# Moving GpSimd's products of w_o with the gate behind VectorE's last SiLU products

### What does this kernel compute?

```python
def _mixer_out(parts, att, conv_w, w_out_conv, w_out_mla, w_o):
    xc, bc, cc, gc, _, _, _, gm, g_conv, g_mla = parts
    y_conv = (jax.nn.silu(gc) * bc * _short_conv(cc * xc, conv_w)) @ w_out_conv
    y_mla = (jax.nn.silu(gm) * att.reshape(att.shape[:2] + (D_MLA,))) @ w_out_mla
    merged = jax.nn.sigmoid(g_conv) * y_conv + jax.nn.sigmoid(g_mla) * y_mla
    return merged @ w_o

    y_x = _mixer_out(px, att_x, conv_w, w_out_conv, w_out_mla, w_o)
    x_new = _layer_norm(DEEPNORM_ALPHA * x + gate_x[:, None, :] * y_x, ln_g, ln_b)
```

### Which lines change?

The wait of GpSimd ahead of its first product of w_o goes from 30 to 54 counts of `s_d1d`. VectorE has added 22 counts when its convolution work is done, 30 after 8 of the `ycv` products, 38 after all 16, and 54 after the 16 `attT` products. Nothing else is different.

```diff
@@ -993,7 +993,7 @@
             pool.wait_ge(s_wst[at % 3], 16 * (at // 3 + 1))
             if i == 24:
                 pool.wait_ge(s_gbc, 2)
-                pool.wait_ge(s_d1d, 30)
+                pool.wait_ge(s_d1d, 54)
             if i < 24:
                 pool.tensor_copy(out=resident(i), in_=wst[at % 3][:]).then_inc(s_wcp, 1)
             else:
```

### Where does the old version spend its time?

One profiled execution on the slowest core, in us unless ns is written; L12 is line 12 of the kernel. 1 busy time (PEld: TensorE's weight loads), 2 busy tenths in 40 slices (PEclk: granted clock), 3 DMA queues, 4 the chain that ended last, 5 costly groups with the idle time before them and its releaser, 6 DMA issues.

```text
span 732.4 us, 17506 instructions; the slowest of 8 cores (727.7 to 732.4 us)
## 1 busy us (share of the span) xinstructions
PE 672.3 (92%) x6747; PEld 301.0 (41%) x6747; DVE 343.0 (47%) x430; ACT 422.9 (58%) x514; POOL 149.3 (20%) x119
## 2 busy tenths in 40 slices
PE   3558879999999999999999999998999999999993
PEld 0123324444444444444443444443444444444441
DVE  0044552444362323243512656587435655655668
ACT  1137489999999999999997224423222222232233
POOL 1025620100000000001000443474002232232232
PEclk9989999999999999999999999999999999999997
DMA  8999931320300100001010577765001212212224
GB/s 239 337 327 286 262 102 51 126 60 11 124 31 2 32 2 4 3 2 59 4 31 2 167 235 219 247 187 162 20 1 58 87 59 87 79 66 87 68 76 172
DMA packets 21297, 76.39 MB, mean 104 GB/s; under 512 B 2401, under 2 KB 4961, under 8 KB 19042
## 3 DMA queue, kind: packets, MB, share of 16 engines
q1 hardware_dynamic: 21218, 75.28, 32.7%
HBM read 64.52 MB, written 8.39 MB: 100 GB/s over the span
## 4 chain that ended last, share of the span: by engine, by line
PE 55%; ACT 23%; DMA 8%; issue 7%; DVE 5%; SPq 1%; POOL 1%; ACTq 0%; DVEq 0%; POOLq 0%
ACT pt L778 23%; PE pb L1201 14%; PE pb L962 11%; PE pb L1210 8%; PE pb L803 6%; PE pb L1234 6%; PE pb L819 5%; DMA xst<-ctx_t 4%; DMA kT<-krot 2%; PE pb L573 2%; DMA xst<-x_t 2%; PE pb L840 2%; DVE attT L1074 1%; DVE st L1271 1%; DVE rr L1267 1%
## 5 line engine op out<-in xcount | busy, mean ns | idle before, releaser
L778 ACT ACTIVATE pt<-pb 128x1024 bf16<-128x1024 f32 x288 | 280.2, 1021 | 8.3 <-PE pb L803 2.0
L803 PE MATMUL pb<-qT,kT 128*32 128x512 bf16 x2304 | 179.2, 380 | 7.4 <-ACT pt L778 5.0
L1201 PE MATMUL pb<-hxT,wgt 128*128 128x512 bf16 x512 | 115.6, 379 | 0.0
L962 PE MATMUL pb<-hxT,wbf 128*128 128x512 bf16 x448 | 96.9, 379 | 0.0
L819 PE MATMUL pb<-pt,vals 128*32 128x512 bf16 x1152 | 90.8, 379 | 0.0
L803 PEld LDWEIGHTS pb<-qT,kT 128*32 128x32 bf16 x2304 | 51.2, 94 | 93.0 <-issue 89.2
L1168 ACT ACTIVATE sgc<-pb 128x512 f32<-128x512 f32 x32 | 19.1, 597 | 101.4 <-PE pb L1201 100.0
L1201 PEld LDWEIGHTS pb<-hxT,wgt 128*128 128x128 bf16 x512 | 50.1, 98 | 60.4
L281 POOL CAST wbf<-wst 128x1024 bf16<-128x1024 f32 x11 | 11.4, 1043 | 270.8 <-PE pb L840 231.2
L962 PEld LDWEIGHTS pb<-hxT,wbf 128*128 128x128 bf16 x448 | 43.8, 98 | 53.1 <-issue 0.4
L840 PE MATMUL pb<-hxT,wbf 128*32 128x512 bf16 x768 | 59.9, 379 | 0.3
(11 more groups left out here) (117 smaller groups left out, 710.0 us busy)
## 6 DMA issues: line engine op xcount, KB each, us to landing
wst<-w_blk SPq DMA_DIRECT2D x40, 512.0 KB, 5.2
wa<-w_ada SPq DMA_DIRECT2D x8, 1024.0 KB, 16.9
xst<-x_t SPq DMA_DIRECT2D x8, 1024.0 KB, 14.0
wst<-x SPq DMA_DIRECT2D x16, 512.0 KB, 3.6
out<-rr SPq DMA_DIRECT2D x15, 512.0 KB, 2.8
wst<-w_ada SPq DMA_DIRECT2D x8, 512.0 KB, 4.6
wst<-w_o SPq DMA_DIRECT2D x8, 512.0 KB, 3.8
kT<-krot SPq DMA_DIRECT2D x8, 256.0 KB, 8.1
```

The costliest lines, as they stand in the source:

```text
L778: act.activation(out=pt[i % 4][:], in_=Sps[i % 2][:], func=AF.Exp, scale=SM_SCALE).then_inc(s_exp, 1)
L803: ins = pe.matmul(Sps[i % 2][m:m + 32, j * 512:(j + 1) * 512], lhsT=kT[:, h0 + j, kt * 128 + m:kt * 128 + m + 32], rhs=qT[:, qc % 2, h0 + ...
L962: ins = pe.matmul(out, lhsT=wbf[k % 5][:, kc * 128:(kc + 1) * 128], rhs=hxT[:, kc, n * 512:(n + 1) * 512], start=(kc == 0), stop=(kc == 7))
L1201: ins = pe.matmul(gbank(m, t), lhsT=wgt[:, 2 * i + t, kc * 128:(kc + 1) * 128], rhs=hxT[:, kc, n * 512:(n + 1) * 512], start=(kc == 0), st ...
```

### What were the times without the change?

| what | value |
|---|---|
| time, median of 3 runs | 733.27 us |
| runs | 753.9, 731.5, 733.27 us |
| the profiled execution | 733.44 us, span 732.4 us on its slowest core (core 4) |
| spans of the 8 cores | 727.7 to 732.4 us |
| TensorE busy | 672.3 us, 92% |
| ScalarE busy | 422.9 us, 58% |
| VectorE busy | 343.0 us, 47% |
| GpSimd busy | 149.3 us, 20% |

### What happened to the run time?

The edit hardly moved the run time (-0.3%).

| | before | after |
|---|---|---|
| time, median of 12 runs each | 733.49 us | 730.92 us |
| ratio, 95% interval | | 0.997 [0.996, 0.998] |
| profiled execution, span of its slowest core | 732.4 us (core 4) | 729.8 us (core 7) |
| TensorE idle at its first branch matmul, the 8 cores | 0.66 to 3.00 us | no idle time on any core |

A forecast was written before the change was run, and what follows sets the result against it. TensorE was taken to bound the gate and output stages but for one gap; removing 3.00 us idle and 1.48 us of lowered clock saves 4.5 us, giving 728.8 us, range 726.0 to 732.5 us.

The forecast's parts named there:

- Where it acts, and which way: Ahead of TensorE's first branch matmuls: the 3.00 us gap goes, as the last attT product ends near 496 us.
- The lockstep of the two engines: VectorE's last nine attT products alternate with GpSimd's eight products, 2.51 us each against 0.69 us without a GpSimd neighbour.
- The sum "3.00 + 1.48 = 4.5 us": At the branch matmuls: 3.00 us of TensorE idle time plus 1.48 us from a lowered clock, both saved.
- The gain is carried to the end: Output stage: TensorE is busy 40.00 of 40 us, so the whole 4.5 us gain reaches the end.
- The way to the other side: VectorE's three merges per unit each wait out a 2.7 us GpSimd product, stalling TensorE 6 us or more; about 735 us.
- The forecast of four units: In the output stage, merges would be delayed 8.1 us a unit for four units.

### Why was the prediction right in the mechanism and wrong in the size?

The main cause of the gain: in the kernel before, VectorE's attT products, which read two SBUF tiles, take turns with GpSimd's w_o products, 2.76 us a pair in place of 0.69 us, and so TensorE, out of other work, stood idle for 0.66 to 3.00 us until the last attT product was done. After the change no core shows that idle time. The gain was 2.2 us and not the 4.5 us forecast because 4.5 us was the loss of one core alone, the slowest; the other seven had lost 0.82 to 1.69 us each. With the attT products' SiLU read from PSUM, and the GpSimd products left where they were, the kernel took 0.9973 [0.9963, 0.9984] of the time before, as with the change (0.997 [0.996, 0.998]).

Where it acts, and which way: right. TensorE's idle time ahead of its first branch matmuls was forecast to vanish and did; the last attT product was forecast near 496 us and ended at 497.8 us, on a core whose TensorE reached the output stage's gate projections 1.9 us later than the core forecast from.

The lockstep of the two engines, by which the last attT product came too late: right, and shown from three more sides. With the GpSimd products replaced by casts of 1.04 us, which leaves the gate out, the time was 0.9977 [0.9966, 0.9987] of before. With their start held back only until eight attT products were left, all eight collided, TensorE stood idle for 3.4 us on every core, and the time was 1.0047 [1.0034, 1.0060] of before. With four left the collision ended just before TensorE needed the result, and the time was 0.9971 [0.9959, 0.9982].

The Trainium skill's page "SBUF — State Buffer", section "SBUF: two separate sides", states that a VectorE instruction with two SBUF inputs and a GpSimd instruction that reads SBUF contend for a shared port pair, which the one that starts first gets for its whole instruction. The runs agree in kind: 2.76 us a pair with two SBUF inputs, and with one the attT products keep their 0.69 us. But two instructions that shut each other out for their whole length would take 2.35 + 0.69 = 3.04 us a pair; the 2.76 us measured are 0.28 us less, and no run here shows which part of them overlaps.

The sum "3.00 + 1.48 = 4.5 us", an idle time and what a lowered clock cost behind it, taken off the kernel's time: this is the step that failed. Together the terms were right for the core they were read from, core 4, whose loss was 4.48 us. (Of the 1.48 us some 0.16 us is not the clock's: cores that kept the full clock also took 3.61 us in place of 3.45 us for the 16 branch matmuls behind an idle time.) But the page shows the slowest core, and that core was the slowest because it had lost most: on the other seven the loss was 0.82 to 1.69 us, with no lowered clock. The metric is the slowest of eight cores. Core 4 without its loss would have ended at 727.9 us, and the kernel's time then passes to the next, core 3, with 731.3 us, which itself loses only 1.69 us: 729.6 us. So the gain to expect of that execution was 732.4 - 729.6 = 2.8 us, where the profiled executions differ by 2.6 us and the medians by 2.2 us. The waits of the other seven cores, in the same trace, show it. That is one execution, but others bear it out: in 20 executions of the kernel before on another chip the slowest core ended only 0.1 to 2.6 us behind the next, and there the mean span of a core fell by 1.5 to 1.6 us with each of the three edits that removed the idle time (casts, the SiLU in PSUM, and the start held back until four attT products were left).

The gain is carried to the end: right. TensorE is busy for 40.00 of 40 us in the window from 520 to 560 us after the change too, and the chain goes from the gate matmuls into the branch matmuls without a break. From the third unit to the end of the program every core takes 223.3 to 223.7 us, before and after.

The way to the other side, that GpSimd's products would now hold up all three merges of a unit by 2.7 us each: it did not come. Only one of the three is held, the addition that reads two SBUF tiles, for 1.91, 1.47 and 2.85 us in the first three units; the two that read a PSUM bank take 0.67 to 0.69 us beside the same products. A unit's merges then need at most 0.69 + 0.69 + 2.85 = 4.2 us of the 5.2 us that TensorE takes for it, and TensorE's rows show no idle time up to 560 us on any core. The forecast of four units was also too many by its own count, as eight products, three to a unit, last for not quite three. The move costs nothing: the products end at 517.8 us, and w_o is first read at 547.9 us.

### What carries over to other kernels?

A page of the slowest core is a selected case: before a wait on it is subtracted from the kernel's time, read the same wait on all cores, subtract each core's own loss and take the slowest of what remains. Where VectorE and GpSimd both read SBUF in long instructions, count the pairs that meet and compare their sum with the slack of the engine that waits; a start in between can be worse than an early or a late one. The collision can be ended, or kept short enough to cost nothing, by moving the GpSimd work, by giving GpSimd a shorter instruction, or by giving the VectorE instruction an input in PSUM, and here all three brought about the same 0.2 to 0.3%.

### What did the runs show of the hardware that was not expected?

The clock after a gap was uneven. With the GpSimd products held back until eight attT products were left, TensorE had the same gap of 3.40 to 3.42 us on all eight cores after the same work, and on four cores the granted clock fell (16 branch matmuls took 5.30 us on three and 6.29 us on one, against 3.61 us on the others). In the kernel before, the gap of 3.00 us lowered it on the one core that had it, and those of 0.66 to 1.53 us on none. Why some cores kept their clock through the same gap stays open.

The largest gap does not belong to the earliest start. As long as at least eight attT products were left, the gap was on the whole the smaller the more GpSimd's first product led the end of TensorE's projections: 16.8 us ahead 0.66 us, 15.3 us ahead 1.53 us, 13.0 us ahead 3.00 us, 12.0 us ahead, with the products held back until eight attT products were left, 3.42 us. At 5.1 us ahead, with four left, there was none, as then too few attT products were left to be held up.

The hold shows in two forms in the trace. In part it is within the length of the held instruction (attT products of up to 2.84 us), in part it is idle time that the chain calls issue (1.93 us ahead of a product of 0.82 us). A mean duration alone shows only part of it.
